# Next pair's query and key projections placed in the tail of the first layer's recurrence

**Trace summary.** How to read it: one execution, slowest core, us unless ns; L and a number is a source line. 1 busy time by engine, 2 the same in 40 slices (tenths; PEclk the granted TensorE clock), 3 DMA queues, 4 the chain that set the end, 5 groups by cost and what they waited for, 6 DMA issues and landing times. The chain is left out here.

```text
span 2289.8 us, 31323 instructions
## 1 busy us (share of the span) xinstructions
PE 1945.8 (85%) x10961; PEld 1053.7 (46%) x10962; DVE 857.1 (37%) x2010; ACT 455.3 (20%) x842; POOL 408.3 (18%) x417
## 2 busy tenths in 40 slices
PE   5996878687988999999999957985799899999993
PEld 2443434344444554555555523632545455555551
DVE  2026262626482322322333317297522233232332
ACT  0114141424011111111111101283111111111110
POOL 0003030303011121222222212020112122222121
PEclk9998999998889999999999978997799999999997
DMA  9105172514345999999999936312579999999974
GB/s 307 49 37 167 44 287 90 185 44 186 116 161 202 342 385 371 377 370 355 380 375 376 366 149 259 95 37 78 199 260 393 385 397 383 374 381 364 377 283 165
DMA packets 157595, 581.05 MB, mean 254 GB/s; under 512 B 29552, under 2 KB 55408, under 8 KB 116928
## 3 DMA queue, kind: packets, MB, share of 16 engines
q1 hardware_dynamic: 130560, 517.63, 59.9%
q0 software_dynamic: 25216, 40.17, 5.1%
q10 hardware_dynamic: 1728, 22.02, 2.3%
HBM read 580.47 MB, written 51.07 MB: 276 GB/s over the span
## 5 line engine op out<-in xcount | busy, mean ns | idle before, releaser
L1254 POOL DMA_INDIRECT A<-token_rows,half x128 | 135.1, 1055 | 924.8 <-DVE half L1247 923.6
L1281 PE MATMUL PS<-W,A 128*64 128x256 f32 x2176 | 265.0, 398 | 27.0 <-DMA W<-in_exp_w_down 15.7
L1302 DVE SCALAR_TENSOR_TENSOR A<-A,PS 64x256 f32<-64x256 f32 (+1 forms) x128 | 61.6, 481 | 583.9 <-ACT A L1447 583.9
L1298 PE MATMUL PS<-W,A 128*64 128x512 f32 (+1 forms) x768 | 233.2, 597 | 0.0
L1283 PE MATMUL PS<-W,A 128*128 128x512 f32 x448 | 204.2, 609 | 24.3 <-DMA W<-in_exp_w_down 15.7
L1281 PEld LDWEIGHTS PS<-W,A 128*64 128x64 f32 x2176 | 177.5, 143 | 95.3 <-issue 26.9
L1447 ACT ACTIVATE A<-PS 64x256 f32<-64x256 f32 (+1 forms) x128 | 48.5, 379 | 705.7 <-PE PS L1281 403.2
L1269 PEld LDWEIGHTS PS<-ident,A 64*128 64x128 f32 (+1 forms) x1024 | 124.0, 198 | 97.6 <-issue 97.6
L1481 DVE COPY A<-PS 64x512 f32<-64x512 f32 (+1 forms) x128 | 88.6, 693 | 164.0 <-PE PS L1298 164.0
L1283 PEld LDWEIGHTS PS<-W,A 128*128 128x128 f32 x448 | 84.7, 194 | 124.9 <-issue 115.7
L1269 PE MATMUL PS<-ident,A 64*128 64x64 f32 (+1 forms) x1024 | 140.7, 278 | 0.0
(11 more groups left out here) (297 smaller groups left out, 2439.4 us busy)
## 6 DMA issues: line engine op xcount, KB each, us to landing
W<-in_exp_w_gate SPq DMA_DIRECT2D x96, 1024.0 KB, 8.2
W<-in_exp_w_up SPq DMA_DIRECT2D x96, 1024.0 KB, 11.1
W<-in_exp_w_down SPq DMA_DIRECT2D x96, 1024.0 KB, 17.6
W<-in_ada_w SPq DMA_DIRECT2D x24, 2048.0 KB, 7.5
HT<-in_exp_w_gate SPq DMA_DIRECT2D x32, 1024.0 KB, 7.3
HT<-in_exp_w_up SPq DMA_DIRECT2D x32, 1024.0 KB, 10.1
A<-in_exp_w_down SPq DMA_DIRECT2D x32, 1024.0 KB, 17.4
W<-in_ev_w_in SPq DMA_DIRECT2D x24, 512.0 KB, 7.5
```

Source lines behind the costliest of these rows:

```text
L1254: return pool.indirect_dma_start(XG[o][0:sl, :], None, hd, bass.IndirectOffsetOnAxis(ap=IX[q][0:sl], axis=0), bounds_check=n_tok - 1, oob_ ...
L1281: mm = pe.matmul(PS[g][64 * n:64 * n + 64, 0:HID], x, w[:, n, k, :], start=(k == 0), stop=(k == KD - 1))
L1298: mm = pe.matmul(y, HX[o][:, sl * m:sl * m + sl], wd[:, m, 512 * n:512 * n + 512], start=(m == 0), stop=(m == 1))
```

**Starting point.**

| | us |
|---|---|
| median of 3 runs (lowest to highest) | 2291.22 (2289.64 to 2292.33) |
| profiled execution, its own time | 2291.65 |
| span of that execution | 2289.8 |
| TensorE busy | 1945.8 (85%) |
| VectorE busy | 857.1 (37%) |
| ScalarE busy | 455.3 (20%) |
| mean granted TensorE clock | 0.928 of full |

**Computes.**

```python
qx, kx, vx, hq_x, ff_x, fb_x, hi_x, hg_x = [to_heads(t) for t in jnp.split(hx @ w_in, N_EVEN_PARTS, axis=-1)]
...
na_x = neighbourhood_attention(qx * scale, kx, vx, kc, vc, rpb)   # 8 heads of 64
...
    oc_d, s_ctx = hgrn2_direction(hqc, -jnp.expm1(g_c), hi_c, g_c, s0, d == 1)
    ox_d, _ = hgrn2_direction(hqx, -jnp.expm1(g_x), hi_x, g_x, s_ctx, d == 1)
...
# the readout: o * rsqrt(mean(o * o)) * norm_g * silu(gate), per head
out_x = jnp.concatenate([from_heads(na_x), hgrn2_readout(o_x, hg_x, norm_g)], axis=-1) @ w_out
```

**Change tried.** The query and key products of pair p+1 are issued in the recurrence block of pair p, in four places: four query products after `inside()`, the other four query products after the means, and the eight key products after the spread. ScalarE still evacuates both in the attention block. In the fourth pair the same places take the first seven of eight products of both halves of the first output tile; the eighth needs this pair's own `mixT` and stays in `project_norm`. The bias bands of a pair move from `W` to two stretches of `MOD`, are loaded one block earlier, and get their window added in two operations instead of one.

```diff
--- before.py
+++ after.py
@@ -402,7 +402,7 @@
 
         qT, kT = tail(0, T), tail(512, T)
         VA, VH = cut(A, 0, NT, 512), cut(A, 2048, NT, 512)
-        BT = tail(1536, 2, 6, CH)
+        BT = [MOD[:, 64:448], MOD[:, 1536:1920]]
         Sb = [tail(2304 + 512 * i, 512) for i in range(2)]
         Pr = [tail(3328 + 512 * i, 512) for i in range(2)]
         PT = [tail(4352 + 512 * i, 512) for i in range(2)]
@@ -417,6 +417,28 @@
             "update", "state", "diff", "exp", "level", "score", "merged", "gated", "gate", "out", "osum", "square",
             "mean", "root", "scale", "spread")}
 
+        mixT2 = A[:, 12032:16128]
+
+        def project_part(pe, n, lo, hi):
+
+            arrived(pe, evo[n])
+            for k in range(lo, hi):
+                pe.matmul(PS[n], plain_cols(mixT2, k, 0), view(evo[n])[:, k, :], start=(k == 0), stop=False, skip_group_check=True)
+
+        def query_key(pe, p, part, lo=0, hi=KD):
+
+            arrived(pe, na_w[p])
+            for k in range(lo, hi):
+                mm = pe.matmul(PS[part][:], view(na_w[p], part)[:, k, :], HTt[:, k, :], start=(k == 0), stop=(k == KD - 1),
+                               skip_group_check=True)
+            if hi == KD:
+                mm.then_inc(chunk_used if part else na["proj"], 1)
+
+        def load_bands(sp, p):
+
+            for h in range(2):
+                sp.dma_start(BT[h].rearrange("p (o w) -> p o w", w=CH), a["rpb_band"][:, 2 * p + h]).then_inc(na["bias_in"], 16)
+
         def attention(p):
 
             i = na_w[p]
@@ -425,7 +447,7 @@
                 def _(sp):
                     if p == 0:
                         sp.dma_start(window, a["k_window"]).then_inc(na["win"], 16)
-                    sp.dma_start(BT, a["rpb_band"][:, 2 * p:2 * p + 2]).then_inc(na["bias_in"], 16)
+                        load_bands(sp, 0)
                     send(sp, hz_w[p] + 1 + SLOTS)
 
                 @block.gpsimd
@@ -435,12 +457,9 @@
 
                 @block.tensor
                 def _(pe):
-                    arrived(pe, i)
-                    for part in range(2):
-                        for k in range(KD):
-                            mm = pe.matmul(PS[part][:], view(i, part)[:, k, :], HTt[:, k, :], start=(k == 0), stop=(k == KD - 1))
-                        mm.then_inc(chunk_used if part else na["proj"], 1)
                     if p == 0:
+                        query_key(pe, p, 0)
+                        query_key(pe, p, 1)
                         for n, vw in enumerate(all_v):
                             arrived(pe, vw)
                             for t in range(NT):
@@ -531,10 +550,11 @@
                 def _(dve):
                     if p == 0:
                         dve.wait_ge(na["win"], 16)
-                    dve.wait_ge(na["bias_in"], 16 * (p + 1))
-                    bt = BT.rearrange("p h o w -> p (h o) w") if len(BT.shape) == 4 else BT
-                    DV.link(dve.tensor_tensor(bt, bt, window.unsqueeze(1).broadcast_to([P, 12, CH]), ALU.add))
-                    band = tail(1536, 2, 6 * CH)
+                    dve.wait_ge(na["bias_in"], 32 * (p + 1))
+                    for h in range(2):
+                        band = BT[h].rearrange("p (o w) -> p o w", w=CH)
+                        DV.then(dve.tensor_tensor(band, band, window.unsqueeze(1).broadcast_to([P, 6, CH]), ALU.add))
+                    DV.settle()
 
                     def norm(u):
                         t, h = UNITS[u]
@@ -552,7 +572,7 @@
                                 dve.wait_ge(na["exp"], NU * p + u - 1)
                             DV.then(dve.tensor_copy(Sb[u % 2][:, 0:HALF], ps[:, 0:HALF]))
                             at = CH * (2 - 2 * (t - 2))
-                            DV.link(dve.tensor_tensor(Sb[u % 2][:, HALF:T], ps[:, HALF:T], band[:, h, at:at + HALF], ALU.add))
+                            DV.link(dve.tensor_tensor(Sb[u % 2][:, HALF:T], ps[:, HALF:T], BT[h][:, at:at + HALF], ALU.add))
                             src = Sb[u % 2]
                         else:
                             src = ps[:, 0:HALF]
@@ -589,6 +609,8 @@
             with nc.Block() as block:
                 @block.sync
                 def _(sp):
+                    if p + 1 < PAIRS:
+                        load_bands(sp, p + 1)
                     for g in LATER[p]:
                         row_biases(sp, g)
                     if p:
@@ -695,10 +717,18 @@
                             row_products(pe, LATER[p][1], u - 9, PS[2])
                     carried(1)
                     inside()
+                    if p + 1 < PAIRS:
+                        query_key(pe, p + 1, 0, 0, 4)
+                    else:
+                        project_part(pe, 0, 0, 4)
                     pe.wait_ge(hg["square"], p + 1)
                     for t in range(NT):
                         mm = pe.matmul(PS[3][:, 2 * t:2 * t + 2], SQ[:, P * t:P * t + P], ones64[:, 0::64], start=True, stop=True)
                     mm.then_inc(hg["mean"], 1)
+                    if p + 1 < PAIRS:
+                        query_key(pe, p + 1, 0, 4, KD)
+                    else:
+                        project_part(pe, 0, 4, KD - 1)
                     pe.wait_ge(hg["scale"], p + 1)
                     if len(LATER[p]) > 1:
                         pe.wait_ge(row_sum, ROUNDS.index(LATER[p][1]) + 1)
@@ -707,6 +737,10 @@
                             mm = pe.matmul(PS[2][64 * h:64 * h + 64, P * t:P * t + P], TL[0][:, 2 * t + h:2 * t + h + 1].broadcast_to([P, 64]),
                                            ident[:], start=True, stop=True)
                     mm.then_inc(hg["spread"], 1)
+                    if p + 1 < PAIRS:
+                        query_key(pe, p + 1, 1)
+                    else:
+                        project_part(pe, 1, 0, KD - 1)
 
                 @block.scalar
                 def _(act):
@@ -1020,8 +1054,9 @@
                             arrived(pe, cks[n])
                             if i >= 2:
                                 pe.wait_ge(pn["freed"], i - 1)
-                            for k in range(KD):
-                                mm = pe.matmul(PS[2 * (i % 2) + n], lhs(srcT, k, i), view(cks[n])[:, k, :], start=(k == 0), stop=(k == KD - 1))
+                            for k in range(KD - 1 if l == 0 and i == 0 else 0, KD):
+                                mm = pe.matmul(PS[2 * (i % 2) + n], lhs(srcT, k, i), view(cks[n])[:, k, :], start=(k == 0), stop=(k == KD - 1),
+                                               skip_group_check=True)
                             if i == nt - 1:
                                 mm.then_inc(chunk_used, 1)
                             elif n:
```

**Outcome.** Run time went down by 1.1%.

| | before | after |
|---|---|---|
| median, us (executions) | 2290.43 (4) | 2264.14 (4) |
| lowest to highest | 2289.57 to 2292.33 | 2262.82 to 2267.24 |
| profiled execution: own time, span | 2291.65, 2289.8 | 2267.24, 2265.3 |
| TensorE busy | 1945.8 | 1932.2 |
| mean granted clock | 0.928 | 0.935 |

The ratio is 0.9885, 95% interval 0.9871 to 0.9899: 26.3 us less. The forecast was 17 us less. The change is small beside the whole, and clear of the noise.

A forecast was written before the change was run, and what follows sets the result against it. TensorE was taken to bound the pair borders, where nothing overlaps its products. Gains of 6 + 4 + 6 for three pairs, - 3 for scores, + 4 for the fourth make 17 us: 2291.2 - 17 = 2274 us, range 2264 to 2284.

The forecast's parts named there:

- TensorE sets the end at a pair's border: At a pair's border nothing overlaps TensorE's products; second pair: 25.8 us from the inside products' end to the scores.
- The clock gives back about half: Busy TensorE keeps the high clock through means, spread and products: 7 us a pair; low in the first half, some 3.5.
- What is left per border, forecast as 18.4 us: Products 14.0, means and spread 1.9, border 1.1, exposed evacuations about 1.3: about 18.4 us instead of 25.8.
- The discounts, 6 instead of 7 us for a pair, 4 for the second, and minus 1 each for the scores: Reduced border gains: 6 us for first and third pair, 4 for the second, minus 1 each for slower first scores.
- The discount for the scores: Longer idle at the border may lower the clock of the next pair's first scores: minus 1 us each.
- A busy queue costs the second pair something: At the second pair's end, weights follow a load landed at 342.37 on a busy queue; some products wait: gain 4.
- the discount (3): Second pair's gain put at 4 us, where 7 us a pair was estimated, because some weights wait on a busy queue.
- The fourth pair, forecast as 5 less 1 for the clock: Fourteen output projection products moved into the fourth tail; VectorE's first norm gates the transposes: gain 5, less some clock, 4.
- The way to the other side: Late weights in every tail, means queued at half clock, late norm parameters: borders lose about a microsecond each, 2296; slower 0.02.

**Why the prediction was right in kind and too small.**

The main cause: at the end of each pair's recurrence TensorE idled while other engines made the norm of the outputs, and it then ran at the low clock. The change puts the next pair's query and key products into that idle time. Between the end of the recurrence's last products and the next pair's scores 17.6, 17.6 and 17.8 us now pass, where 25.6, 25.8 and 25.2 did; with 4.0 us at the output projection that is 27.6 us. The stretches between give back 0.8 us of it, net, up to there and another 2.4 us behind, so that the profiled executions end 24.5 us apart; the medians are 26.3 us apart (ratio 0.9885, 0.9871 to 0.9899). The forecast was 17 us less, 2274 us with a range of 2264 to 2284. The measured 2264.14 us lies at the very edge of that range, which is luck and no support for the sizes in the sum.

**TensorE sets the end at a pair's border: held.** What was taken from its chain of work there came off the total almost whole. The first border's 8.1 us are: 3.9 of idle time (3.23 before the means, 0.67 before the spread); 1.8 for means and spread, 0.95 + 1.09 instead of 1.87 + 1.98; 2.0 for the sixteen products (16.07 before, now three groups of 3.70, 3.68 and 7.13 that overlap the rows beside them by 0.4); and 0.35 at the stage's border, 1.44 of idle time instead of 1.10 + 0.69.

**The clock gives back about half: held.** The granted clock was 0.51 (the 1.2 GHz level) through means and spread, after an idle stretch of 3.2 us; in the changed kernel it is 1.00 (2.4 GHz) throughout. The Trainium skill, "TensorE: Matmul & The Clock Gate", section "What's actually happening", says that the default state is throttled and that activity releases the throttle. The traces agree, 0.51 behind the idle stretch and 1.00 where products fill it. To show its share, a kernel put five useless products into the waits and left all real ones where they were. It took 12 us less than the kernel before (ratio 0.9947, 0.9925 to 0.997), 3.4, 3.6 and 3.0 us at the borders and 3.6 at the output projection: its sixteen real products took 13.97 us instead of 16.07, and means and spread fell by the same 1.8. At the output projection that is nearly all of the 4.0. At the borders the rest comes from real work standing in the idle time: a kernel with the products moved over the border but all behind the spread, so that the waits stayed empty, took as long as before (ratio 0.999, 0.9978 to 1.0003). That kernel also had the new place and the earlier loads of the attention's bias bands, so these are not what pays.

**What is left per border, forecast as 18.4 us: this term was a little too large.** It was 17.6, 17.6 and 17.8. I had counted 1.1 us for the border and 1.3 for the two evacuations; both together took 1.44 (1.73 at the third). The border shrank to 0.3, as VectorE's last writes, on which the stage's end had waited, now run under the key products. And the evacuations start only 0.5 us apart, so that two cost 1.13.

**The discounts, 6 instead of 7 us for a pair, 4 for the second, and minus 1 each for the scores: these are the terms that failed.** They took off 8 us in all, and nothing of it was there at the borders of the changed kernel. The next pair's weights were not late at the second pair's end: the query products follow the inside products with no wait, and that border gave 8.3 us. The idle 1.44 us before the scores did not lower the clock: the attention stages show 1.00, as before. With 7 us for each pair and no discount the sum would have been 25. The discount for the scores is not baseless, though. With only the first three borders changed, the clock fell behind the 1.73 us of idle time at the third border, and six records behind the scores took 4.54 us instead of 2.84; behind the same 1.73 us in the changed kernel it stayed at 1.00. So it can cost 1.7 us at a border in one execution and nothing in another.

**A busy queue costs the second pair something: there was a loss, but not this one.** I had the next pair's weights come late behind the second pair, which did not happen. What came late was the last load of modulation weights, within the recurrence, and that the loss (2.2 us of lead) is near the discount (3) is luck. That load came 7.5 us earlier, TensorE 9.1, so the wait grew from 1.67 to 3.26 us; the products behind it took 2.83 instead of 1.90, and the inside products were another 0.6 slower. The wait did not grow because TensorE reached the recurrence early. With all moved products behind the spread TensorE began it only 1.8 us earlier than before, and waited 3.23 us at the same place. Counted from the start of the changed kernel's recurrence, the load landed 0.6 us later than before and TensorE was ready for it 1.0 us earlier. All changed kernels have the bands' loads at the head of this block; whether these delay the load was not tried and stays open.

**The fourth pair, forecast as 5 less 1 for the clock: held.** The gain was 4.0 us to the third tile of the output projection. TensorE reached the transposes early and waited 3.46 us for the first tile's norm, whose parameters are loaded only when the stage begins; behind this idle time the clock was at 0.50 and the transposes took 1.97 us instead of 1.05. With the three borders alone the kernel was 22 us faster than before (15 to 30); its trace puts 3.9 us on the fourth. With all fourteen products moved but the waits left empty, the same stretch grew by 1.8 us.

**The way to the other side** (the next weights late at every pair's end, and the first products there at the half clock) did not occur: the eight passes behind the inside products took 3.70 us at the first, second, third and fourth border alike.

**What to carry to other kernels.**

Where TensorE waits on a short chain of other engines, price the wait with its clock: here 3.9 us of idle time at the first border cost 3.8 us more in slow rows around and behind it, and work that was needed anyway removed both. Where the real work cannot come earlier, even useless products there can pay: they took 3.0 to 3.6 us off each of the four borders. Moving work over a stage's border pays for the idle time that it fills, not for the crossing: the same move behind the waits gave nothing in all (1.1 to 1.8 us at three borders, lost again elsewhere). Look as well for what the next stage loads at its own start: work taken ahead of it delays these loads, and the output projection, where this made a new wait of 3.46 us, gained 4 us where the other borders gained 7 to 8.

**What the runs showed of the hardware.**

In the rows looked at here, idle stretches of 3.2 to 3.5 us on TensorE were each followed by slow rows: means of 1.87 us, or 1.62 in the fourth pair, instead of 0.95; modulation products of 2.83 instead of 1.90; transposes of 1.97 instead of 1.05 with a clock of 0.50. Shorter ones went both ways. The 1.44 us before the scores left the clock at 1.00 in the changed kernel. The 1.73 us at the third border left it at 1.00 there, and was followed by 0.75 and 0.60 in the kernel with three borders. In the kernel before, at 331.14 us, 2.11 us of idle time behind sparse rows were followed by 0.62. So in these rows the length of one idle stretch alone does not tell the level behind it.

Where the clock was already low, the 1.10 us at a border left it low (0.50 from 232 to 236 us in the kernel before). In the kernel with repeated products it was at 1.00 before these 1.10 us and stayed there: rows that do no useful work held the high level and shortened the sixteen products behind from 16.07 to 13.97 us.

ScalarE's two evacuations of 128x512, 0.60 us each, start 0.5 us apart in the changed kernel.
